# Adding a second tile's expert rows on TensorE, in another place of TensorE's order

### Which function is being tuned?

```python
m = hierarchical_moe(x, ...)                    # 32 experts, two for each token
x = layer_norm(ALPHA * x + m, ln2_g[i], ln2_b[i])
x = x + jax.nn.sigmoid(x @ ple_w_gate[i]) * (p[i] @ ple_w_proj[i])
```

### What was edited?

Tile 2 joins tile 1 in the set whose Y0 and Y1 are added by identity products. VectorE then makes one pass over the tile where it made three. `mix(2)` moves from ahead of `turn_in(0)` to behind `gates(0)`.

```diff
-        ADDED_BY_PE = 1
+        ADDED_BY_PE = (1, 2)
...
-                    if t == ADDED_BY_PE:
+                    if t in ADDED_BY_PE:
                         pe.wait_ge(self.s_y[t], 32)
                     for u in range(2):
                         us = slice(u * SLOTS, (u + 1) * SLOTS)
                         bank = PS[:, self.mix_bank(t) + u, :]
-                        m = pe.matmul(bank, R["last"][us, t, :], ys[0][us, :], start=True, stop=t != ADDED_BY_PE)
-                        if t == ADDED_BY_PE:
+                        m = pe.matmul(bank, R["last"][us, t, :], ys[0][us, :], start=True, stop=t not in ADDED_BY_PE)
+                        if t in ADDED_BY_PE:
                             cs = slice(u * NB, (u + 1) * NB)
                             pe.matmul(bank, ident[:, :], Y0[:, t, cs], start=False, stop=False)
                             m = pe.matmul(bank, ident[:, :], Y1[:, t, cs], start=False, stop=True)
...
                 mix(0)
                 mix(1)
-                mix(2)
                 turn_in(0)
                 gates(0)
+                mix(2)
                 turn_in(1)
                 gates(1)
                 mix(3)
...
-                    if t == ADDED_BY_PE:
+                    if t in ADDED_BY_PE:
                         dve.wait_ge(self.s_mixed, t + 1)
                         own.mark(dve.scalar_tensor_tensor(X[:, t, :], X[:, t, :], ALPHA, mixed, ALU.mult, ALU.add))
```

### Where does the old version spend its time?

One profiled execution on the slowest core, in us unless ns is written; L12 is line 12 of the kernel. 1 busy time (PEld: TensorE's weight loads), 2 busy tenths in 40 slices (PEclk: granted clock), 3 DMA queues, 4 the chain that ended last, 5 costly groups with the idle time before them and its releaser, 6 DMA issues. The chain is left out here.

```text
span 1612.3 us, 17759 instructions
## 1 busy us (share of the span) xinstructions
PE 1410.4 (87%) x6408; PEld 720.0 (45%) x6408; DVE 440.2 (27%) x1075; ACT 351.3 (22%) x707; POOL 239.0 (15%) x352
## 2 busy tenths in 40 slices
PE   6998999997777898989998988989988788899897
PEld 5886783332222333326544656853322223233246
DVE  3436360000000110129169353440000000010075
ACT  3224011111011110114245674111101111011041
POOL 0004011211111111100101253011111111111100
PEclk8999979999999999999999999979999999999998
DMA  8130777999999999993700003589999999999951
GB/s 291 52 131 7 293 285 284 427 427 428 430 428 429 429 427 429 422 361 108 273 1 1 0 2 117 230 337 386 428 430 428 429 429 429 429 428 427 403 223 53
DMA packets 79366, 482.62 MB, mean 299 GB/s; under 512 B 18432, under 2 KB 20484, under 8 KB 46536
## 3 DMA queue, kind: packets, MB, share of 16 engines
q1 hardware_dynamic: 66568, 462.71, 69.3%
q0 software_dynamic: 10240, 16.82, 2.8%
q10 hardware_dynamic: 2496, 2.25, 0.4%
HBM read 474.91 MB, written 23.59 MB: 309 GB/s over the span
## 5 line engine op out<-in xcount | busy, mean ns | idle before, releaser
L987 PE MATMUL PS<-wide,w 128*64 128x512 f32 x1984 | 449.7, 602 | 48.6 <-ACT w L1006 29.0
L1001 PE MATMUL PS<-slim,w 128*64 128x512 f32 x992 | 249.5, 648 | 81.0 <-issue 79.7
L987 PEld LDWEIGHTS PS<-wide,w 128*64 128x64 f32 x1984 | 136.5, 138 | 330.1 <-issue 252.2
L1001 PEld LDWEIGHTS PS<-slim,w 128*64 128x64 f32 x992 | 83.1, 148 | 242.1 <-issue 240.0
L1013 DVE TENSOR_TENSOR w<-w,PS 128x256 f32<-128x256 f32 x64 | 26.9, 421 | 540.6 <-ACT w L1010 540.6
L1010 ACT ACTIVATE w<-PS 128x256 f32<-128x256 f32 x64 | 24.5, 383 | 502.4 <-PE PS L987 502.4
L1661 ACT ACTIVATE w<-PS,w 128x512 f32<-128x512 f32 x62 | 42.6, 687 | 312.3 <-PE PS L1001 312.3
L1528 POOL COPY w<-w 128x1 uint32 (+1 forms) x62 | 11.2, 181 | 661.5 <-ACT w L1661 661.5
L1016 DVE COPY w<-PS 128x256 f32<-128x256 f32 x64 | 27.1, 424 | 297.1 <-PE PS L994 297.1
L960 POOL DMA_INDIRECT w<-x_rows,w x64 | 67.5, 1055 | 71.8 <-POOL w L1521 51.0
L966 POOL DMA_INDIRECT y_rows<-w x62 | 63.3, 1022 | 54.8 <-POOL w L1528 54.8
(11 more groups left out here) (279 smaller groups left out, 1893.5 us busy)
## 6 DMA issues: line engine op xcount, KB each, us to landing
wide<-in_moe_w_gu SPq DMA_DIRECT2D x124, 2048.0 KB, 25.6
slim<-in_moe_w_down SPq DMA_DIRECT2D x62, 2048.0 KB, 25.6
w<-in_moe_w_gu SPq DMA_DIRECT2D x4, 2048.0 KB, 11.7
wide<-in_ple_w_gate SPq DMA_DIRECT2D x4, 2048.0 KB, 14.4
w<-in_ab_w_in SPq DMA_DIRECT2D x2, 2048.0 KB, 13.8
w_in<-in_ab_w_in SPq DMA_DIRECT2D x2, 2048.0 KB, 7.4
out_raw<-in_ab_w_out SPq DMA_DIRECT2D x2, 2048.0 KB, 10.5
XT<-in_moe_w_down SPq DMA_DIRECT2D x2, 2048.0 KB, 20.5
```

Source lines behind the costliest of these rows:

```text
L987: m = pe.matmul(PS[u * SLOTS:(u + 1) * SLOTS, 2 + q, :], xeT[q][:, k, :], gu[k].rearrange("p (a u c) -> p a u c", a=2, u=2)[:, :, u, :], s ...
L1001: m = pe.matmul(PS[u * SLOTS:(u + 1) * SLOTS, 6 + q, :], gT[:, k, :], dn[k][:, u * NB:(u + 1) * NB], start=(k == 0), stop=(k == FF // P - 1))
```

### How long did it take before?

| what | before |
|---|---|
| time, median of 3 runs | 1610.6 us (1610.14 to 1613.47) |
| time of the profiled execution | 1614.19 us |
| its span | 1612.3 us |
| TensorE busy | 1410.4 us (87%) |
| VectorE busy | 440.2 us (27%) |
| ScalarE busy | 351.3 us (22%) |
| mean granted clock of TensorE | 0.959 |

### What was predicted before the run?

TensorE was taken to bound the kernel: tile 2's longer mix adds 4.8 us in each layer, 9.6 us in all, giving 1620.2 us, slower by 0.6%, with 8 chances in 10 for 1617.5 to 1622.5 us.

### Faster or slower?

The kernel now needs 0.7% more time.

| what | before | after |
|---|---|---|
| time, median of 4 runs each | 1611.21 us | 1622.26 us (1621.6 to 1623.35) |
| ratio | | 1.007, 95% interval 1.0054 to 1.0085 |
| profiled execution, its span | 1614.19 us, 1612.3 us | 1621.77 us, 1619.9 us |
| TensorE, VectorE busy | 1410.4, 440.2 us | 1414.5, 433.6 us |

The kernel became slower by 0.7%: 11 us between the medians, 8.7 to 13.7 us by the interval. The ratios of the experiments further down are to 21 further runs of the kernel before, whose median was 1612.51 us, 1.3 us above the four runs here. A difference between medians of the two sets is uncertain by that much.

The account below looks back on a forecast made before the run.

Parts of the forecast that it names:

- TensorE's list sets the end of the stage: End of layer 1, and likewise layer 0: time added to TensorE reaches the end, time taken from VectorE does not.
- 4.8 us in each layer: Tile 2's mix becomes like tile 1's, 5.94 us in place of 1.13 us, paid once in each layer.
- 9.6 us in all: Tile 2's longer mix on TensorE's list, 4.8 us paid once in each layer, gives 9.6 us.
- The earlier start of tile 0's gates is given back: Tile 0's gates start about 1.1 us earlier, which is lost again behind them.
- VectorE's lateness just fits: VectorE falls some 6 us behind, against tile 3's 1.7 us slack and TensorE's 4.8 us; stall up to 1 us possible.
- Two VectorE passes less bring nothing: Two passes of about 1.2 us per layer leave VectorE, off the chain, so they save no time.
- The rival: VectorE's passes pace the stage; two fewer per layer save 4.9 us, 1605.7 us; faster by over 0.2% given 0.04.

### Why was the prediction right?

**TensorE's list sets the end of the stage: right.** The forecast was that time added to TensorE's list reaches the end, and time taken from VectorE does not. The main cause of the slowdown is the work that the change puts into TensorE's list, which is the path there but for one short copy by ScalarE, the same before and after. Tile 2's mix (the products that bring its expert rows into the PSUM banks) grew from 1.06 to 5.92 us, and the stage in layer 1 from 60.42 to 65.17 us, 4.75 us longer. With the four identity products of tile 2 left out, and all else as in the change, the stage was 60.44 us long and the kernel took 1612.81 us, level with the kernel before (ratio 1.0006, 0.9993 to 1.0019).

**4.8 us in each layer: right.** The size was read from tile 1, whose mix already had this form, and not from the count of products. The mix itself grew by 4.86 us. Four identity products at 0.86 us are 3.4 us. Most of the rest comes from the placing products, which use 64 of TensorE's 128 rows each. Two that follow each other take 1.06 us; one alone takes 1.05 us, so the second is free until an identity product comes between them. The last 0.4 us are the two identity products that stand directly behind a placing product and take 1.05 us each in place of 0.86 us. With the two placing products of each of these mixes put side by side again and the identity products behind both, the mix fell from 5.92 to 4.69 us, and the kernel took 1618.47 us. The Trainium skill, "TensorEngine Tiling (Array Packing)", Overview, Theoretical Speedup, gives a factor of up to 2 for products whose contraction is at most 64; the pair here shows that factor, 1.06 us for two against 1.05 us for one.

**9.6 us in all: right within what can be measured.** Twice 4.75 us is 9.5 us, inside the 8.7 to 13.7 us of the interval; 1620.2 us was forecast, with a range up to 1622.5 us, and 1622.26 us measured. Of the 2 us between them 0.6 us are the kernel before, whose median was 1611.21 us and not the 1610.6 us that the forecast started from. The 1.5 us between 9.5 us and the medians' difference are not traced to anything. They are within the scatter: against 21 further runs of the kernel before, with a median of 1612.51 us, the difference would be 9.75 us. In the profiled pair layer 0 itself grew by 3.15 us only, mostly because the kernel before waited 1.27 us for rows from DRAM that the other execution did not wait for; the forecast, which took layer 0 to be like layer 1, did not count that wait.

**The earlier start of tile 0's gates is given back: right.** The forecast had the gate products of tile 0 start 1.1 us earlier, because tile 2's mix no longer stands ahead of them, and lose that again behind them. With the mix moved and nothing else changed, the stage was 60.42 us long, as before, and the kernel took 1611.63 us (ratio 0.9994, 0.9984 to 1.0004). What the place does for the grown mix was not in the forecast: with identity products in the old place TensorE waited 2.46 us for tile 2's rows and the stage was 69.34 us long, against 65.17 us in the changed kernel, so in those traces the new place saves some 4 us of layer 1. How much it saves on average is not shown: that kernel took 1624.74 us, 2.5 us more than the changed one, and the two intervals overlap.

**VectorE's lateness just fits: right, with a little more room than thought.** VectorE has to wait for tile 2's longer mix, and the forecast asked whether it still has tile 3 ready in time. VectorE idles 8.75 us for that mix in each layer. Tile 3 was ready 0.9 us before its transposition, where it had been 1.7 us; the two figures of the forecast, 6 us later against TensorE's 4.8 us, would have left 0.5 us. The kernel before had a wait of 0.51 us for ScalarE within tile 3's normalisation, which the changed kernel does not have; that would make up the difference. No stall appeared, where up to 1 us a layer had been thought possible.

**Two VectorE passes less bring nothing: right.** They were also removed in the kernel without tile 2's identity products, and its time stayed that of before (1612.81 us). The rival, that VectorE paces the stage and the change would end at 1605.7 us, is ruled out by that.

### What carries over to other kernels?

Before work is moved to another engine, look which engine the chain of waits runs through at that place: 2.5 us taken from an engine with slack bought nothing, and 4.8 us given to the one without slack were paid in full, once a layer. Price added products from a place of the same kernel that already has their form, and look at what stands next to each: half-height products that follow each other can cost as much as one. A product that needs late data belongs behind work that is ready: with the grown mix in its old place TensorE waited 2.46 us for the rows in one execution, and the clock fell behind the wait.

### What did the runs show of the hardware?

A wait can be followed by a slower clock. With tile 2's grown mix back in its old place, TensorE stood idle for 2.46 us at tile 2's rows. The granted clock stayed at 1.00 for the first 1.1 us of work behind that, was at 0.50, the lower level of 1.2 GHz, from 1555 to 1558 us, and was 1.00 again from 1559.0 us. The mix took 1560.41 - 1552.92 = 7.5 us instead of 5.84 us. A shorter wait for the same rows in layer 0, 1.47 us, was followed by products of the usual length. The same is seen among the expert products of the kernel before: behind an idle stretch of 2.50 us, which ended at 658.02 us, the granted clock was 0.50 from 658.8 to 662 us, while behind one of 2.33 us, which ended at 642.22 us, it stayed at 1.00. So the fall comes behind idle stretches, but not behind each of them.

A change between products of 64 and of 128 rows costs about 0.2 us: a float32 product of 512 columns takes 0.86 us behind one of its own kind, and 1.05 us as the first behind the other kind. It is not the change of PSUM bank: with the placing products side by side, an identity product that goes to another bank than the one ahead of it still takes 0.86 us. The Trainium skill, "TensorEngine Tiling (Array Packing)", Tiling Modes, Key Properties, states that changing the tiling mode drains TensorE; the 0.2 us agree with such a drain, though no run here shows that the mode changes, or what the engine does in them.
